# An earlier switch from 1 MB halves to 2 MB units to 4 MB pairs in the weight stream of a 32-expert layer

### What is the reference?

```python
a = clamped_swiglu(xb @ w_up[e] + b_up[e])     # w_up[e]: 1024 x 2048
return a @ w_down[e] + b_down[e]               # w_down[e]: 1024 x 1024
```

### What does the change do?

Three constants change, and one follows. `PAIRED` falls from 6 to 4. `HALF_END` falls from 22 to 16, so that units 11 to 15 (and unit 10 in `extra`) come in halves and units 16 to 23 as 2 MB units. `EXTRAS` holds unit 10 alone, so units 21 and 32 go into the ring, and `user_of_place(g)` is g-10 for every g from 21 on (it stays g-11 for 11 to 20). The pairs of experts 4 and 5 are in the written-out part. `pair_at` and the starting place follow from `slot_of`. What TensorE, VectorE, ScalarE and GpSimd compute is unchanged, and so are the bytes.

```diff
-    PAIRED = 6
+    PAIRED = 4
...
-    HALF_END = UNITS + EXPERT_UNITS * HALVED
-    EXTRAS = (UNITS, 2 * UNITS + 1, 3 * UNITS + 2)
+    HALF_END = UNITS + EXPERT_UNITS
+    EXTRAS = (UNITS,)
```

### What did one profiled run look like?

How to read it: one execution, slowest core, us unless ns; L and a number is a source line. 1 busy time by engine, 2 the same in 40 slices (tenths; PEclk the granted TensorE clock), 3 DMA queues, 4 the chain that set the end, 5 groups by cost and what they waited for, 6 DMA issues and landing times.

```text
span 1061.6 us, 12734 instructions
## 1 busy us (share of the span) xinstructions
PE 1029.0 (97%) x5102; PEld 406.4 (38%) x5102; DVE 204.0 (19%) x603; ACT 155.8 (15%) x394; POOL 21.3 (2%) x49
## 2 busy tenths in 40 slices
PE   9999999999999999999999999999999999999996
PEld 7777653333333333333333233333333332333332
DVE  3435532111111111111111011111121111011112
ACT  2334441111111111111111000111100110011102
POOL 5001000000000000000000000000000000000000
PEclk9999999999999999999999999999999999999999
DMA  9993489999999999999999999999999999999995
GB/s 284 318 361 111 182 332 367 421 428 430 430 433 434 430 432 430 427 433 431 433 433 432 431 430 431 431 435 431 434 430 430 428 432 433 428 430 427 427 424 228
DMA packets 37976, 423.35 MB, mean 399 GB/s; under 512 B 8608, under 2 KB 12752, under 8 KB 19888
## 3 DMA queue, kind: packets, MB, share of 16 engines
q1 hardware_dynamic: 37424, 422.34, 95.0%
q10 hardware_dynamic: 512, 0.42, 0.1%
HBM read 421.70 MB, written 1.05 MB: 398 GB/s over the span
## 4 chain that ended last, share of the span: by engine, by line
PE 70%; DMA 26%; DVE 1%; SPq 1%; ACT 0%; issue 0%; DVEq 0%
PE ps L1289 26%; DMA ring<-in_w_up_dram 26%; PE ps L1322 16%; PE ps L1336 4%; PE ps L1217 4%; PE ps L1015 4%; PE ps L1112 3%; PE ps L1022 2%; PE ps L1242 2%; PE ps L1271 1%; PE ps L1258 1%; PE ps L1308 1%; DVE work L1818 1%; PE ps L1139 1%; PE ps L1302 1%; DMA ring<-in_w_in_dram 1%
## 5 line engine op out<-in xcount | busy, mean ns | idle before, releaser
L1289 PE MATMUL ps<-ring,work 128*64 128x512 f32 x1888 | 418.0, 599 | 16.8 <-DMA ring<-in_w_up_dram 16.8
L1289 PEld LDWEIGHTS ps<-ring,work 128*64 128x64 f32 x1888 | 132.7, 138 | 299.8 <-issue 268.2
L1322 PE MATMUL ps<-ring,work 128*64 128x512 f32 x1008 | 223.3, 595 | 3.1 <-DVE work L1818 1.0
L1789 DVE TENSOR_SCALAR work<-ps 128x512 f32<-128x512 f32 x31 | 21.4, 692 | 610.2 <-PE ps L1289 603.4
L1322 PEld LDWEIGHTS ps<-ring,work 128*64 128x64 f32 x1008 | 70.0, 137 | 136.7 <-issue 127.7
L881 ACT ACTIVATE work<-work 128x512 f32<-128x512 f32 x31 | 19.5, 630 | 448.2 <-DVE work L1789 448.2
L1336 PE MATMUL ps<-work 64*128 64x512 f32 x256 | 63.6, 615 | 0.7 <-ACT work L897 0.7
L1217 PE MATMUL ps<-xt,work 128*64 128x512 f32 x256 | 60.7, 593 | 1.0 <-ACT work L897 0.8
L897 ACT ACTIVATE work<-ps 128x512 f32<-128x512 f32 x32 | 19.1, 597 | 229.9 <-PE ps L1322 229.9
L1015 PE MATMUL ps<-extra,ring 128*128 128x256 f32 x192 | 43.0, 380 | 0.5 <-DMA ring<-in_w_in_dram 0.5
L1015 PEld LDWEIGHTS ps<-extra,ring 128*128 128x128 f32 x192 | 35.9, 190 | 5.8 <-DMA ring<-in_w_in_dram 0.9
(11 more groups left out here) (267 smaller groups left out, 546.2 us busy)
## 6 DMA issues: line engine op xcount, KB each, us to landing
ring<-in_w_up_dram SPq DMA_DIRECT2D x46, 4096.0 KB, 38.1
ring<-in_w_down_dram SPq DMA_DIRECT2D x23, 4096.0 KB, 38.3
ring<-in_w_up_dram SPq DMA_DIRECT2D x24, 2048.0 KB, 22.2
ring<-in_w_down_dram SPq DMA_DIRECT2D x11, 2048.0 KB, 16.3
ring<-in_w_up_dram SPq DMA_DIRECT2D x19, 1024.0 KB, 10.2
ring<-in_w_down_dram SPq DMA_DIRECT2D x12, 1024.0 KB, 9.4
ring<-in_w_in_dram SPq DMA_DIRECT2D x6, 1024.0 KB, 11.2
ring<-in_w_out_dram SPq DMA_DIRECT2D x4, 512.0 KB, 9.8
```

The source lines that it names most:

```text
L1289: t = pe.matmul(UP[h * 64:h * 64 + 64, a, :], xgT[:, k, :], row[:, a * 64:(a + 1) * 64, h, :], start=False, stop=(k == KD - 1), skip_group ...
L1322: t = pe.matmul(ps[h * 64:(h + 1) * 64, XG, :], aT[:, j, u * 64:u * 64 + 64], w[:, j * D + h * 512:j * D + (h + 1) * 512], start=(u == 0 a ...
L1789: dve.tensor_scalar(t1, up_pairs[:, 0], 7.0, None, ALU.min).then_inc(swi, 1)
```

### How long did it take before?

| | |
|---|---|
| median of 3 executions | 1064.7 us (1064.17 to 1064.78) |
| the profiled execution, its own time | 1063.68 us |
| its span | 1061.6 us |
| TensorE busy | 1029.0 us (97% of the span) |
| data moved by DMA | 423.35 MB, mean 399 GB/s |
| 4 MB DMAs of ring | 69 (46 up, 23 down) |
| TensorE idle before line 1289, ended by a DMA landing | 16.8 us |

### What did the forecast say?

The weight stream was taken as the bound from near 560 us, with early losses kept: 3.0 us from dry queues (0.9 gain included) plus 1.5 for instruction packets, 1064.7 + 4.5 = 1069.2 us, own range 1068.7 to 1069.8.

### Did it help?

Run time stayed within half a per cent, up by 0.45%.

The kernel after takes 1068.85 us (median of 6, 1068.22 to 1069.75), the kernel before 1064.26 in the same series: a ratio of 1.0045, interval 1.0034 to 1.0055, so **4.6 us slower**. The forecast was 1069.2, with 4.5 us more. The profiled execution took 1069.75 us with a span of 1067.9.

The account below looks back on a forecast made before the run.

Parts of the forecast that it names:

- The bound and the place: Weight stream first held by free places, later the bound; what it loses before 300 us stays lost: 3.0 us late.
- Both dips: DMA share was to dip at about 213 to 214.5 and 239.5 to 241.5 us.
- if the issue at 239.31 finds work in the queue: Sign of a wrong prediction: pair 26/27 was to be issued into a dry queue, dry for 2.3 us.
- The gain of larger loads: Units 16 to 21 as whole units, 24 to 35 as pairs: 0.9 us gained at most, if the queue never runs dry.
- The restart: Time an empty queue needs until data flows, at unit 21 and pair 26/27: 2.3 us, bounds 2.0 and 2.7.
- Instruction packets: Each holds up one DMA engine in rotation over eight; three steps of 1.5 us against two before: 1.5 us more.
- the last quiet point: Start of the packet count in before: exactly eight packets from there to the first step, eight more to the second.
- Packets 1, 9 and 17 would then show: Of 18 packets behind the dry queue, up to 1000 us, the first at about 253.5, these three give steps.
- TensorE's idle time: Idle time before line 1289 was to rise from 16.8 to about 21 us.
- Same number of steps: Rival: steps tied to place or time, not the dry spell; only the 3.0 us, so 1067.7 us; chance 0.20.
- The queue is not dry, the change does nothing: Rival: pair 26/27 issued over 2 us earlier than 239.31; 1063.8 us; chance 0.07.
- Each load pays a fixed cost: Rival: 12 loads fewer at 2.3 us each save 27.6 us: 1037.1 us; chance 0.03, any faster result included.

Follow-up runs that it names:

- late26: Kernel after with pair 26/27 made to wait for unit 18, not 17: 1072.69 us against 1064.12 for before, ratio 1.0082.
- late30: Kernel after with pair 30/31 made to wait for unit 23, not 21: 1075.63 us against 1064.47 for before, ratio 1.0105.
- the repeats: Kernel after, unchanged, run twice more: 1069.68 and 1069.48 us.
- half16: Kernel before with halves ended at unit 16 and nothing else changed: 1064.91 us against 1064.12, ratio 1.0007.
- pair5: Kernel after with PAIRED = 5, so pairs begin with unit 30: 1068.82 us against 1064.47 for before, ratio 1.0037.
- pair6: Kernel after with PAIRED back at 6: 1067.43 us against 1064.12 for before, ratio 1.0028.
- again1: Kernel after, unchanged, run a second time: 1069.68 us.
- extra1: Kernel before with the eleventh place used once and nothing else changed: 1065.94 us against 1064.12, ratio 1.0016.
- half18: Kernel before with halves up to unit 17 and whole units from 18: 1064.90 us against 1064.47, ratio 1.0004.
- tail17: Kernel before with TAIL = 17, not 22, five more experts written out: 1065.28 us against 1064.47, ratio 1.0008.

### Why was the prediction right?

**The bound and the place: right, and shown.** Two stages, a stream with no slack behind 300 us, and a queue that runs dry, or nearly so, at two places. Both dips stand where they were put, with SP's issues within 0.3 us of the shifted ones, and TensorE's first wait for a landing on line 1289 came earlier, as forecast (517.4 against 599.6 us). late26 and late30 show the rule by one held-back pair alone: what the stream loses early is still lost at the end. Pair 36/37 landed 3.7 and 6.9 us later than in after, and the times are 3.8 and 6.8 us longer.

One sign that the prediction named for being wrong did come up: "if the issue at 239.31 finds work in the queue". It found 2.0 us of it in after, 2.8 and 3.2 in the repeats. The dip came all the same, so the place was right and the reason, an empty queue at that issue, was not.

**The gain of larger loads: right in the row, not seen in the time.** In after, units 18 and 19 land 4.89 us apart and the pairs in a full queue 9.71, apart from the steps. In half16 one landing, 0.9 us late, is more than this gain.

**The restart: mis-sized.** The step "how long an empty queue needs until data flows ... I take 2.3" (bounds 2.0 to 2.7) is the term that failed. For an idle or nearly idle queue it holds: 7.2 - 4.89 = 2.3 for unit 21 (1.1 us queued), 2.6 for the idle pair in late30. (The "lone 1 MB" of the prediction, issued at 161.80, still had 0.4 us before it; two truly lone ones, at 123.80 and 134.74, landed after 4.5 us, 2.0 beyond their service.) But I used it as the work that must be queued for a load to be hidden, and the loads that were issued into a nearly empty queue needed more: 4.5 us for 2 MB in half16 (3.5 queued, 0.9 late), 4.3 for pair 26/27 in after (2.0 queued), 3.7 and 4.8 in its repeats, 5.3 for pair 32/33 in pair5. The trace of before held a hint: the half issued at 163.52 landed after 6.2 us, at 169.7, where the load before it had landed at 166.4; with 2.9 us queued it came 0.9 us late:

```profile
ring<-in_w_up_dram SPq DMA_DIRECT2D x1, 1024.0 KB, 6.2
```

Of the 5.2 us by which the stream is late at pair 36/37, 3.0 are there before the pairs begin and 2.2 come with pairs 24/25 and 26/27. The line between them is unit 23, issued at 220.62 in after and at 216.96 before; times to landing:

```profile
ring<-in_w_down_dram SPq DMA_DIRECT2D x1, 2048.0 KB, 10.9
```

```profile
ring<-in_w_down_dram SPq DMA_DIRECT2D x1, 2048.0 KB, 11.6
```

It landed at 231.5 against 228.6, where the forecast had 229.3, 0.7 us late. The times put 3.3 us on pair6 and 1.3 on the pairs, a like split within their spread.

Not all of the 3.0 need be restart. Unit 23 itself came 1.5 us late in after though it found 4.5 us queued, and instruction packet 11, at 226.6 us, lay in it. By the prediction's own rule (the next packet behind a dry queue shows at once) this packet should have been counted, and it was not: the count began at 253.5. Against it, in pair6 and again1 unit 22, due before packet 11 began, came 1.8 and 1.9 us late, and unit 23 was then nearly in step (0.0 and 0.3 us). Units 22 and 23 together came 1.6 to 2.2 us late in each of the seven traces with halves only to unit 15 and the eleventh place used once, so restart and packet can't be told apart here.

**Instruction packets: right in kind, wrong in the count.** The steps come eight packets apart: at 17 and 25 in before, 19 and 27 in extra1, 20 and 28 in late26. They are not always one step: pair6 has 1.1 us at 14, 22 and 30 and 0.4 us at 18 and 26, and half16 and half18 are split likewise. Over eight packets the parts make 1.2 to 1.7 us. What the prediction called the last quiet point (176 us) was no quiet one, as the queue was last near empty at 162 us: it lies just behind a third step of before, a half unit issued at 168.67 that landed 1.5 us late with packet 9. So the steps of before are at 9, 17 and 25, and the first is the first packet behind an empty queue, which fits the rule. That each packet holds up one engine is still an inference, since no row names engines. "Packets 1, 9 and 17 would then show" failed: in after it was the fourth, twelfth and twentieth (332, 831 and 1053 us), by inference because the restart had itself left one engine behind, and packets on the others were hidden. Three steps fell behind 250 us as forecast, but the third came so late that TensorE waited only 0.6 us for it. Against two steps before, this term gave almost nothing, where 1.5 us were forecast. In late30, where the restart was shorter, the first packet did show at once, and after the idle spell at 263 to 266 us the next one again. Why a load in a queue that is not quite empty starts up to 2 us late, and by a different amount each time, stays open: that some engines restart behind the rest is an inference, as no row names them.

So 4.5 us were forecast as 3.0 + 1.5, and measured as some 5 for the restarts and about 0 for the packets: **the sum was right by luck, with two errors that cancel**.

**TensorE's idle time** before line 1289 did not rise to 21 us, as the prediction had it; the page of after gives 16.5:

```profile
L1289 PE MATMUL ps<-ring,work 128*64 128x512 f32 x1920 | 429.1, 603 | 16.5 <-DMA ring<-in_w_up_dram 16.5
```

It counts 32 records more than the earlier trace rows, and 11 us more busy. Why the idle time did not rise stays open; the landing times are the better witness here.

No rival's time came true. "Same number of steps" was right in its mechanism: two steps before the last up units in both kernels, so the third cost next to nothing; its 1067.7 failed by the restarts. "The queue is not dry, the change does nothing" needed an issue over 2 us before 239.31; it came at 239.53, the two dips are there, and the time rose. "Each load pays a fixed cost" is excluded by the landings 9.71 us apart. The Trainium skill (DMA: Bandwidth & Descriptors, "Anatomy of one DMA") gives about 2.0 us as a DMA's fixed part, fitted on loads that GpSimd issues; the loads here are issued by SyncE, and lone ones without an instruction packet needed 2.0 to 2.6 us, near that figure.

No kernel here is faster than that of before; half18 can't be told from it.

### What carries over to other kernels?

When a stream of weights is the bound later on, look for the place where it is still held by free buffers, write down for each load the work queued at its issue, and see to it that this does not fall below some 5 us: here loads that found less than 4 us came up to 2.3 us late, and none that found more came over 0.5 us late without an instruction packet. Larger loads save a few hundredths of a microsecond each, and they or a lost place cost whole microseconds once the queue runs that low. The time of a lone load is a lower bound for that margin, not the margin. And when two terms of a forecast were never measured, a right sum proves neither: read both in the trace after.

### What did the runs show of the hardware that was not expected?

- A load issued while 1.1 to 4 us of work were queued landed up to 2.3 us later than one service time behind the load before it, or not late at all (late30, 3.8 us queued); with over 5 us queued and no instruction packet near, none behind 160 us was more than 0.3 us late. The delay varied by over 2 us between executions (12.3 to 14.5 us to landing for pair 26/27).
- On an idle queue a load needed 2.0 to 2.6 us beyond its service time, and a 2 MB one 3.5 to 3.8 us where one 16 KB instruction packet fell into it.
- In a full queue such packets go with delays of 1.2 to 1.7 us per eight, in one step (before, after), two (half16, pair6) or four (tail17).
- What the stream had lost was not made good while the queue was full: that of after was 5.2 us late at 300 us and 5.3 us late at 1040 us.
